# The end of a mixture-of-experts program: the last down weight's slot, and the last product, scatter and final norm cut by column halves and token tiles

### Which function is being tuned?

```python
def swiglu(h, wg, wu, wd):
    return (jax.nn.silu(h @ wg) * (h @ wu)) @ wd

def moe_swiglu(h, w_router, wg, wu, wd):
    logits = (h @ w_router).astype(jnp.float32)
    top_v, top_i = lax.top_k(logits, TOP_K)
    gate = jax.nn.softmax(top_v, axis=-1)
    comb = jnp.sum(jax.nn.one_hot(top_i, N_EXPERTS, dtype=jnp.float32) * gate[..., None], axis=-2)
    out = jnp.zeros_like(h)
    for e in range(N_EXPERTS):
        out = out + comb[..., e:e + 1].astype(h.dtype) * swiglu(h, wg[e], wu[e], wd[e])
    return out
...
        h = rms_norm(x, norm_ffn[layer])
        ...
            x = x + moe_swiglu(h, moe_router[j], moe_wg[j], moe_wu[j], moe_wd[j])
    return rms_norm(x, norm_final)
```

### Which lines change?

The last down weight is loaded whole into slot 0, as soon as slot 0's last gate weight has been split, and it is split there by the same helpers. On VectorE its low part comes ahead of the last activation's low part; 11 short matmuls stand where there were 40. The last down product finishes output columns 0 to 511 first, then 512 to 1023; each half is taken out of PSUM, scattered to both token tiles and added to `x` on its own. The final norm's squares are summed by halves and tiles, the gain is multiplied into `xs` ahead of the statistics, the power is taken tile by tile, and the last scaling is done by VectorE for tile 0 and by ScalarE for tile 1. ScalarE issues the store of its tile itself.

```diff
--- before.py
+++ after.py
@@ -221,7 +221,8 @@
         m_silu, m_mul, mt_done, ma_hi, ma_lo = sem("m_silu"), sem("m_mul"), sem("mt_done"), sem("ma_hi"), sem("ma_lo")
         md_hi, md_lo, ohT_done, ohT_ready, sc_done, sc_add = (sem("md_hi"), sem("md_lo"), sem("ohT_done"),
                                                               sem("ohT_ready"), sem("sc_done"), sem("sc_add"))
-        last_in, fin_ready = sem("last_in"), sem("fin_ready")
+        fin_ready, x_fin, fin_ssq, fin_ms, fin_rstd = sem("fin_ready"), sem("x_fin"), sem("fin_ssq"), sem("fin_ms"), sem("fin_rstd")
+        down_out, xg_ready, first_ready = sem("down_out"), sem("xg_ready"), sem("first_ready")
 
         att_steps = [(0, 0), (0, 1), (1, 0), (1, 1), (2, 0), None, (3, 0)]
         units = [(0, 1), (1, 1), (0, 0), (1, 0)]
@@ -326,14 +327,10 @@
                     eb = sp.value_load(items_i[0:1, bass.ds(it - 1, 1)], min_val=0, max_val=E - 1)
                     load_item(it, e, eb)
             last = sp.value_load(items_i[0:1, bass.ds(n_items - 1, 1)], min_val=0, max_val=E - 1)
-            sp.wait_ge(w_lo[2], n_items * MOE_STEPS + (MOE_FILLS[2] - 1))
-            for h in range(2):
-                half = slice(h * 2048, (h + 1) * 2048)
-                sp.dma_start(stage[2][:, half], wm_d[bass.ds(last, 1), MOE_STEPS - 1, 2, :, half].rearrange("o p n -> p (o n)")) \
-                    .then_inc(last_in if h else w_in_ring[2], 16)
-            for t in range(NT):
-                sp.wait_ge(fin_ready, t + 1)
-                sp.dma_start(out_d[t * P:(t + 1) * P, :], xs[:, t, :]).then_inc(out_done, 16)
+            sp.wait_ge(w_lo[0], n_items * MOE_STEPS + MOE_FILLS[0])
+            load_e(last, MOE_STEPS - 1, 2, 0)
+            sp.wait_ge(first_ready, 1)
+            sp.dma_start(out_d[0:P, :], xs[:, 0, :]).then_inc(out_done, 16)
             sp.wait_ge(out_done, 16 * NT)
 
 
@@ -367,7 +364,9 @@
                     pool.dma_start(small[:], small_d[l + 1]).then_inc(small_in, 16)
             pool.wait_ge(items_ready, 1)
             pool.dma_start(gfin[:], gfin_d.partition_broadcast(P)).then_inc(gfin_in, 16)
-            rstd(DEPTH * 2 + 1)
+            for t in range(NT):
+                pool.wait_ge(fin_ms, NT + t + 1)
+                nc.gpsimd.tensor_tensor(stat[:, 6 + t:7 + t], stat[:, 4 + t:5 + t], stat[:, 2:3], ALU.pow).then_inc(fin_rstd, 1)
             pool.wait_ge(gfin_in, 16)
 
 
@@ -662,6 +661,15 @@
 
                 nc.scalar.activation(down_hi[:].rearrange("p (b n) -> p b n", b=2), PS[:, 2:4, :], ACT.Copy, scale=gate_slot).then_inc(md_hi, 1)
 
+            def last_half(hf):
+                act.wait_ge(down_out, hf + 1)
+                nc.scalar.activation(down_hi[:, hf * 512:(hf + 1) * 512], bank(2 + hf), ACT.Copy, scale=gate_slot).then_inc(md_hi, 1)
+
+            def last_square(t, hf):
+                act.wait_ge(x_fin, 2 * hf + t + 1)
+                nc.scalar.activation(junk[:, t, hf * 512:(hf + 1) * 512], x[:, t, hf * 512:(hf + 1) * 512], ACT.Square,
+                                     accum_out=stat[:, 64 + 2 * t + hf:65 + 2 * t + hf]).then_inc(fin_ssq, 1)
+
             def item(it, first=False):
                 for s in range(MOE_STEPS):
                     n = it * MOE_STEPS + s
@@ -708,21 +716,21 @@
             with act.Fori(1, n_items) as it:
                 item(it)
             steps = n_items * MOE_STEPS
-            act.wait_ge(w_used[2], steps + (MOE_USED[2] - 1))
-            for h in range(2):
-                if h == 0:
-                    act.wait_ge(w_in_ring[2], (steps + MOE_FILLS[2]) * 16)
-                else:
-                    act.wait_ge(last_in, 16)
-                half = slice(h * 2048, (h + 1) * 2048)
-                nc.scalar.activation(whi[2][:, half], stage[2][:, half], ACT.Copy).then_inc(w_hi[2], 1)
-                if h == 0:
-                    act.wait_ge(mt_done, steps)
-                    nc.scalar.activation(a_hi[:], bank(4), ACT.Copy).then_inc(ma_hi, 1)
-            act.wait_ge(w_used[2], n_items * MOE_STEPS + MOE_USED[2])
-            down_parts()
-
-            squares(x, NT * DEPTH)
+            hi(0, steps + (MOE_FILLS[0] + 1))
+            act.wait_ge(mt_done, steps)
+            nc.scalar.activation(a_hi[:], bank(4), ACT.Copy).then_inc(ma_hi, 1)
+            for hf in range(2):
+                last_half(hf)
+                if hf:
+                    for t in range(NT):
+                        last_square(t, 0)
+            for t in range(NT):
+                last_square(t, 1)
+            act.wait_ge(fin_rstd, 2)
+            act.wait_ge(xg_ready, 4)
+            nc.scalar.activation(xs[:, 1, :], xs[:, 1, :], ACT.Copy, scale=stat[:, 7:8]).then_inc(fin_ready, 1)
+            act.wait_ge(fin_ready, 1)
+            act.dma_start(out_d[P:2 * P, :], xs[:, 1, :]).then_inc(out_done, 16)
 
 
         @block.tensor
@@ -1234,24 +1242,23 @@
                 item(it)
             steps = n_items * MOE_STEPS
             turn(steps)
-            keep_busy(7, 40)
+            keep_busy(7, 11)
+            pe.wait_ge(w_lo[0], steps + (MOE_FILLS[0] + 1))
             pe.wait_ge(ma_lo, steps)
-            wh, wl = whi[2][:].rearrange("p (c n) -> p c n", c=4), wlo[2][:].rearrange("p (c n) -> p c n", c=4)
-            for h in range(2):
-                pe.wait_ge(w_lo[2], steps + (MOE_FILLS[2] + h))
-                for hf in range(2):
-                    cols = slice(hf * 512, (hf + 1) * 512)
-                    for c in (2 * h, 2 * h + 1):
-                        ins = product(bank(2 + hf), a_hi[:, c * P:(c + 1) * P], a_lo[:, c * P:(c + 1) * P], wh[:, c, cols], wl[:, c, cols],
-                                      False, c == 3)
-            ins.then_inc(w_used[2], 1)
-            pe.wait_ge(md_lo, n_items)
+            wh, wl = whi[0][:].rearrange("p (c n) -> p c n", c=4), wlo[0][:].rearrange("p (c n) -> p c n", c=4)
+            for hf in range(2):
+                cols = slice(hf * 512, (hf + 1) * 512)
+                for c in range(4):
+                    ins = product(bank(2 + hf), a_hi[:, c * P:(c + 1) * P], a_lo[:, c * P:(c + 1) * P], wh[:, c, cols], wl[:, c, cols],
+                                  False, c == 3)
+                ins.then_inc(down_out, 1)
             pe.wait_ge(ohT_ready, n_items)
-            for j in range(4):
-                t, hf = divmod(j, 2)
-                out, sel = bank(4 + j), onehot_T[:, t * P:(t + 1) * P]
-                mm(out, sel, down_hi[:, hf * 512:(hf + 1) * 512], start=True, stop=False)
-                mm(out, sel, down_lo[:, hf * 512:(hf + 1) * 512], start=False, stop=True).then_inc(sc_done, 1)
+            for hf in range(2):
+                pe.wait_ge(md_lo, n_items + hf)
+                for t in range(NT):
+                    out, sel = bank(4 + 2 * hf + t), onehot_T[:, t * P:(t + 1) * P]
+                    mm(out, sel, down_hi[:, hf * 512:(hf + 1) * 512], start=True, stop=False)
+                    mm(out, sel, down_lo[:, hf * 512:(hf + 1) * 512], start=False, stop=True).then_inc(sc_done, 1)
 
 
         @block.vector
@@ -1814,27 +1821,34 @@
                 item(it)
             last = n_items * MOE_STEPS
             multiply(last)
+            lo(0, last + (MOE_FILLS[0] + 1))
             act_lo(last)
-            for h in range(2):
-                dve.wait_ge(w_hi[2], last + (MOE_FILLS[2] + h))
-                half = slice(h * 2048, (h + 1) * 2048)
-                V.tensor_tensor(wlo[2][:, half], stage[2][:, half], f32(whi[2][:, half]), ALU.subtract).then_inc(w_lo[2], 1)
-            down_parts(n_items)
-            for j in range(4):
-                t, hf = divmod(j, 2)
-                dve.wait_ge(sc_done, n_items * 4 + (j + 1))
-                xv = x[:, t, hf * 512:(hf + 1) * 512]
-                ins = V.tensor_tensor(xv, xv, bank(4 + j), ALU.add)
-                if hf:
-                    ins.then_inc(x_ready, 1)
-
-            dve.wait_ge(ssq_done, DEPTH * 2 + 1)
-            V.tensor_scalar(stat[:, 4:6], stat[:, 0:2], 1.0 / D, EPS, ALU.mult, ALU.add).then_inc(ms_done, 1)
-            dve.wait_ge(rstd_done, DEPTH * 2 + 1)
+            for hf in range(2):
+                dve.wait_ge(md_hi, n_items + hf)
+                half = slice(hf * 512, (hf + 1) * 512)
+                V.scalar_tensor_tensor(out=down_lo[:, half], in0=bank(2 + hf), scalar=gate_slot, in1=f32(down_hi[:, half]),
+                                       op0=ALU.mult, op1=ALU.subtract).then_inc(md_lo, 1)
             dve.wait_ge(gfin_in, 16)
+            for hf in range(2):
+                half = slice(hf * 512, (hf + 1) * 512)
+                for t in range(NT):
+                    dve.wait_ge(sc_done, n_items * 4 + (2 * hf + t + 1))
+                    V.tensor_tensor(x[:, t, half], x[:, t, half], bank(4 + 2 * hf + t), ALU.add).then_inc(x_fin, 1)
+                for t in range(NT):
+                    dve.wait_ge(x_fin, 2 * hf + t + 1)
```

(14 more changed lines are left out.)

### What did one profiled run look like?

The page is one execution under the profiler, slowest core; times in us unless marked ns, Lnnn a source line. Parts: engine busy times, 40 slices in busy tenths (PEclk is TensorE's granted clock), DMA queues, the critical chain, the costliest instruction groups (busy, mean ns, idle before and its releaser), DMA issues.

```text
span 1714.5 us, 22148 instructions
## 1 busy us (share of the span) xinstructions
PE 1655.3 (97%) x9025; PEld 1405.8 (82%) x9025; DVE 1229.0 (72%) x879; ACT 1007.0 (59%) x835; POOL 17.3 (1%) x26
## 2 busy tenths in 40 slices
PE   7889999999998999899999999999999999999997
PEld 7769889999876987788878888888888788888885
DVE  5646555444664645888888888888888888888884
ACT  6544343434454434576766767667766677667662
POOL 0000000000000001000000000000000000000000
PEclk9989999999999999899999999999999999999999
DMA  8514425555451345699999999999999998999981
GB/s 312 197 50 160 158 84 206 188 188 199 171 206 50 148 148 197 222 368 362 341 348 356 354 356 344 350 362 346 366 353 351 347 361 341 354 367 346 362 338 73
DMA packets 36327, 459.78 MB, mean 268 GB/s; under 512 B 4144, under 2 KB 4400, under 8 KB 6448
## 3 DMA queue, kind: packets, MB, share of 16 engines
q1 hardware_dynamic: 35424, 455.52, 70.5%
q0 software_dynamic: 848, 3.48, 0.6%
HBM read 457.94 MB, written 1.05 MB: 268 GB/s over the span
## 4 chain that ended last, share of the span: by engine, by line
issue 59%; PE 32%; DVE 4%; ACT 3%; DMA 1%; SPq 0%; POOL 0%; DVEq 0%; ACTq 0%; POOLq 0%
PE PS L734 9%; PE PS L736 9%; PE PS L735 9%; DMA stage<-wl_dram 1%; DVE wlo L1263 1%; ACT probs L418 1%; PE PS L1027 1%; PE PS L999 1%; ACT whi L379 1%; PE PS L740 1%; PE PS L771 1%; PE PS L798 1%; PE PS L817 0%; DVE loA L1281 0%; DVE probs L1306 0%
## 5 line engine op out<-in xcount | busy, mean ns | idle before, releaser
L1263 DVE TENSOR_TENSOR wlo<-stage,whi 128x4096 fp32r<-128x4096 f32 (+2 forms) x226 | 926.4, 4100 | 287.3 <-ACT whi L379 286.1
L379 ACT ACTIVATE whi<-stage 128x4096 fp32r<-128x4096 f32 (+2 forms) x227 | 765.1, 3372 | 366.4 <-DMA stage<-wm_dram 231.3
L734 PE MATMUL PS<-whi,e_hi 128*128 128x512 f32 x896 | 357.1, 399 | 5.7 <-DVE wlo L1263 2.8
L736 PE MATMUL PS<-whi,e_lo 128*128 128x512 f32 x896 | 351.7, 392 | 0.0
L735 PE MATMUL PS<-wlo,e_hi 128*128 128x512 f32 x896 | 350.8, 392 | 0.0
L734 PEld LDWEIGHTS PS<-whi,e_hi 128*128 128x128 f32 x896 | 169.5, 189 | 40.3 <-DVE wlo L1263 3.8
L736 PEld LDWEIGHTS PS<-whi,e_lo 128*128 128x128 f32 x896 | 169.2, 189 | 36.1
L735 PEld LDWEIGHTS PS<-wlo,e_hi 128*128 128x128 f32 x896 | 169.6, 189 | 33.3
L734 PE MATMUL PS<-whi,a_hi 128*128 128x512 f32 x448 | 176.2, 393 | 3.4 <-DVE a_lo L1772 2.4
L735 PE MATMUL PS<-wlo,a_hi 128*128 128x512 f32 x448 | 174.7, 390 | 0.0
L736 PE MATMUL PS<-whi,a_lo 128*128 128x512 f32 x448 | 174.6, 390 | 0.0
(11 more groups left out here) (296 smaller groups left out, 1849.7 us busy)
## 6 DMA issues: line engine op xcount, KB each, us to landing
stage<-wm_dram SPq DMA_DIRECT2D x167, 2048.0 KB, 9.4
stage<-wl_dram SPq DMA_DIRECT2D x20, 2048.0 KB, 8.0
stage<-wf_dram SPq DMA_DIRECT2D x33, 1024.0 KB, 4.8
stage<-wl_dram SPq DMA_DIRECT2D x7, 1816.0 KB, 8.8
w1k<-wl_dram SPq DMA_DIRECT2D x2, 2048.0 KB, 7.7
w1v<-wl_dram SPq DMA_DIRECT2D x2, 2048.0 KB, 12.1
xs<-mem_dram POOLq DMA_DIRECT2D x2, 1024.0 KB, 7.9
stage<-wm_dram SPq DMA_DIRECT2D x2, 1024.0 KB, 6.0
```

Source lines behind the costliest of these rows:

```text
L379: nc.scalar.activation(whi[slot][:, 0:n], stage[slot][:, 0:n], ACT.Copy).then_inc(w_hi[slot], 1)
L734: mm(out, ah, bh, start=start, stop=False)
L736: return mm(out, al, bh, start=False, stop=stop)
L1263: V.tensor_tensor(wlo[slot][:, 0:n], stage[slot][:, 0:n], f32(whi[slot][:, 0:n]), ALU.subtract).then_inc(w_lo[slot], 1)
```

### How long did it take before?

| | |
|---|---|
| median of 3 runs | 1719.57 us |
| the profiled execution's own time | 1716.31 us |
| its span in the trace | 1714.5 us |
| TensorE matmuls busy | 1655.3 us, 97% of the span |
| VectorE busy | 1229.0 us, 72% |
| ScalarE busy | 1007.0 us, 59% |
| GpSimd busy | 17.3 us, 1% |
| mean granted TensorE clock | 0.991 |
| DMA | 459.78 MB, mean 268 GB/s |

### What was predicted before the run?

The kernel's end was taken as a serial chain on one core, each step waiting for the one before. Gains of 3.7 us before the last down product and 1.2 behind it sum to 4.9, hence 1714.7 us, between 1712.4 and 1718.0.

### Faster or slower?

The kernel needs nearly the same time, 0.36% less.

The changed kernel takes 1715.63 us (median of 12 runs, 1708.98 to 1722.12), the kernel before, run 12 times beside it, 1723.47 us (1717.74 to 1728.59). The ratio of the two, with its 95% interval, is 0.9964 (0.9949 to 0.9979): 6.2 us faster, between 3.6 and 8.8. (The two medians lie 7.8 us apart, which is inside that interval.) Single executions of one kernel lie up to 13 us apart here, so a part of the change that is worth 1 us can't be read from the times; it is read from the traces.

The account below looks back on a forecast made before the run.

Parts of the forecast that it names:

- The start of the product: Between last transpose and last down product: product starts near 1691.45 instead of 1695.12, a gain of 3.7 us.
- The activation's high part: ScalarE's part of the activation's split behind the last transpose: about 0.6 us, half of 1.11 us plus overhead.
- The reason given for the old wait: TensorE waited from 1690.06 because the weight's first half was split, at 1695.0, after the activation's low part on VectorE.
- What follows the product: Start of last down product to last scaled tile: 15.0 us instead of 16.2, a gain of 1.2.
- VectorE's additions, gain multiplications and small operations: Final norm, in series on VectorE: four additions 2.5 us, four gain multiplications 2.5, four tiny statistics operations 0.6.
- the two evictions of the second half: Behind the last down product: 1.35 us, halves of 1.11 and 1.28.
- two powers on GpSimd: Final norm, after the statistics operations: 1.15 us.
- The stretch behind it: After the last scaling: the stores' landing stays as it is.
- Why that gain is small: Behind the product, gain 1.2 us: the halves overlap little, since VectorE does more operations than before.
- The way to end slower: First power and ScalarE's own store stall on first-run code: 8.2 us come back, about 1723 us; slower had 0.05.
- The total: Whole kernel: 4.9 us gained, hence 1714.7 us, 0.28% less, between 1712.4 and 1718.0.
- faster by over 0.3%: Outcome for the whole kernel's time, chance 0.40; within 0.3% had 0.55, slower 0.05.

Follow-up runs that it names:

- run 12: Not a run's label, but part of "run 12 times": the unchanged kernel before, executed 12 times beside the changed kernel, median 1723.47 us (1717.74 to 1728.59).

### Why was the prediction right, and the step of it that was wrong?

**The main cause.** The kernel is faster mainly because the last down product starts 3.56 us sooner after the last transpose, 2.10 us instead of 5.66; that is 3.6 of the 4.90 us by which the tail, from the last transpose to the end, became shorter. Before, the last down weight went to the slot whose split copy TensorE was still reading; ScalarE could begin to split it only when the product of the step before was done, and the activation's high part was queued behind the first half of it on ScalarE. This is ScalarE's timeline in the kernel before:

```profile
1689.74 1.91 ACT L718 ACTIVATE whi<-stage 128x2048 fp32r<-128x2048 f32 x1 [13.89 <-PE PS L736]
1691.56 0.58 ACT L721 ACTIVATE a_hi<-PS 128x512 fp32r<-128x512 f32 x1
```

The weight was issued at 1678.80 in two halves that landed 6.0 us after their issue, by about 1685.3, and lay there until 1689.74. In the slot of the gate weights it is split 3.8 us before the last transpose begins. With the new slot and the early load alone, in an execution that kept TensorE's clock (it had 20 short matmuls ahead of the scatter), the tail from the last transpose to the end fell from 25.04 to 21.49 us, 3.55 of the 4.90 us. Cutting product, eviction and scatter by column halves gave 1.51 more (19.98 us with the norm of before), and the new final norm gave nothing (20.14 us). Of the slot part, the free split copies and the early whole load were not separated: with the whole load left late the product started 7.07 us after the transpose, but late halves, as the kernel before has them, were not run, and from its rows they would start the product at about 1692.0 instead of 1695.12, an estimate.

**The start of the product: right in size, its reason in part.** A gain of 3.7 us was predicted, 3.56 measured. The activation's high part was priced at 0.6 us, from half of a 1024-column eviction plus overhead, and took 0.60. The reason given for the old wait was only part of it: the prediction has the weight's split late because it came after the activation's low part on VectorE. The row above shows that ScalarE began the high part only at 1689.74, when the product of the step before ended; VectorE could have begun at 1691.65 and began at 1692.78, so the order on VectorE accounts for 1.1 us.

**What follows the product: right in sum.** 15.0 us were predicted from the product's start to the last scaling, 14.89 measured; before it was 16.21. Single terms were off and cancelled: VectorE's additions, gain multiplications and small operations 5.6 predicted, 5.1 measured; the two evictions of the second half (copies out of PSUM, the high part by ScalarE, then the low part by VectorE) 1.35 against 1.47; two powers on GpSimd 1.15 against 1.38. The stretch behind it was to stay as it was and did: 3.17 us before, 3.15 after.

**Why that gain is small: wrong.** The prediction said that the halves overlap little because VectorE has more operations. The halves and the new norm were priced as one sum, which hid that one of the two gives all of it. With the halves kept and the old norm put back, the tail was 19.98 us: the halves overlap well, for 1.51 us. The end of the last eviction (its low part, on VectorE) comes 7.24 us after the product's start instead of 8.19 (7.23 or 7.24 in all four kernels with halves that kept the clock there), and by then the scatter of the first half is done, so that VectorE goes on with the additions at once, where it waited 0.82 us before. It is the rearranged norm that gives nothing. From the end of that eviction to the end of the last scaling the old norm took 7.54 us and the new one 7.65, and their rows show where: up to the end of the small statistics operations 5.06 us instead of 4.22, since four gain multiplications of about 0.6 us stand where VectorE had only waited 1.66 us for the squares; for the powers with their waits 1.44 instead of 0.84; for the last scaling 1.15 instead of 2.48. The order has a part in it: the scatter of the second half was done by 1705.56, but its additions began at 1706.74, behind the gain multiplications and statistics of the first half. No run puts them ahead.

The shorter scaling is real: on fp32 data in SBUF the scaling by a per-partition number alone took 0.75 us for 1024 columns, the fused one with the gain 1.28. The Trainium skill, "VectorE: DVE Perf Modes", section "The perf-mode tier table (the rule you actually need)", has an fp32 `tensor_scalar` in SBUF at 1227 ns and a `tensor_tensor` at 2293 ns for 2048 elements, 1.9 times. The fused operation, which also reads two tensors, took 1.7 times as long as the plain scaling here, so the trace agrees in direction.

**Two engines at the end: worth nothing either way.** ScalarE's scaling took 1.15 us. With VectorE doing both tiles the last one was ready 0.4 us sooner after its power, and the tail was 20.13 instead of 20.14 us, since the second store then came 0.83 us behind the first, not 1.22, and took 3.1 instead of 2.7 us to land: 3.9 us from the first store's issue either way.

**The way to end slower did not come.** It was that code which runs for the first time late stalls: GpSimd's first power would take 4.67 us as one earlier power did, and ScalarE's own store would lose as much. The two powers took 1.38 us together, and ScalarE issued its store 0.02 us after the scaling, in 0.39 us. The kernel before already spoke against it. The power of 4.67 us at 668.78 is the third of four at its line, the others took 0.56 us each, and the final norm's own power, after 1001.88 us without work on GpSimd, took 0.72:

```profile
237.06 0.56 POOL L363 TENSOR_TENSOR stat<-stat 128x1 f32<-128x1 f32 x1 [89.55 <-DVE stat L1551]
...
1708.10 0.72 POOL L349 TENSOR_TENSOR stat<-stat 128x2 f32<-128x2 f32 x1 [1001.88 <-DVE stat L1832]
```

What made the one power slow is not known; it took 4.67 us at the same place in all eight traces.

**The total.** 4.9 us and 0.28% were predicted, a ratio of 0.9964 (0.9949 to 0.9979) measured, whose interval holds 0.28%. The measured 0.36% is on the side of "faster by over 0.3%", which had a chance of 0.40, against 0.55 for a change within 0.3%; the interval, 0.21 to 0.51%, reaches over the border. The 1.3 us between the measured 6.2 us and the 4.9 us of the traces are not shown to be anything but the scatter of the runs. The eight traces of this study reach the last transpose between 1684.77 and 1694.96 us although the code of the loop is the same in all; that spread is twice the size of the effect. The predicted 1714.7 us agrees with the measured 1715.63 partly by luck, because the kernel before, run beside the new one, was at 1723.47 us and no longer at 1719.57.

### What carries over to other kernels?

When the last load of a chain waits for a buffer, look at who still reads the buffer that its conversion writes, not only at the landing: a slot whose last user is earlier took 3.6 us out of a 25 us tail. Whether the load must move up with the slot is open: left late and whole, it made the kernel 0.32% slower than it had been, and late halves, which would do by an estimate, were not run. Shorten the short matmuls that fill TensorE's wait to the new wait (40 in place of 11 cost 2.6 us), and before spreading a final norm over more operations count whether the engine that gets them has idle time there.

### What did the runs show of the hardware?

TensorE's granted clock fell from the 2.4 GHz level to the 1.2 GHz level in one execution after an idle gap of 2.53 us and not in another after 2.52 us; in a third, with 20 short matmuls in that gap and 0.33 us idle, it stayed up, and the tail was 0.86 us shorter than in the first. With the load left late, it fell within 5.27 us of idle time too, and it came back to 1.00 about 4 us into the product. The Trainium skill, "TensorE: Matmul & The Clock Gate", section "Part 1: The HAM clock gate (the "warmup" mystery)", says that the clock has two states, 1.2 GHz when idle and 2.4 GHz when busy, and that the point at which it rises varies from run to run. The traces agree on the two states, 0.50 and 1.00; that the fall varies too is seen in the gap of 2.5 us, which went both ways.

A whole 2 MB load that was alone on the queues took 7.7 us to land, two 1 MB loads issued back to back 6.0 us each after their own issue. Two stores of 512 KB landed after 2.7 us each when issued 1.22 us apart, and after 2.7 and 3.1 us when 0.83 us apart.
